# A decoder layer on eight cores: all gathered v rows added by TensorE, mixer and compression moved ahead in the front

**Profiler page.** How to read it: one execution, slowest core, us unless ns; L and a number is a source line. 1 busy time by engine, 2 the same in 40 slices (tenths; PEclk the granted TensorE clock), 3 DMA queues, 4 the chain that set the end, 5 groups by cost and what they waited for, 6 DMA issues and landing times.

```text
span 325.4 us, 3312 instructions; the slowest of 8 cores (315.7 to 325.4 us)
## 1 busy us (share of the span) xinstructions
PE 187.8 (58%) x1055; PEld 88.9 (27%) x1055; DVE 197.0 (61%) x454; ACT 63.6 (20%) x161; POOL 97.6 (30%) x95
## 2 busy tenths in 40 slices
PE   7799999599989499240339340233440440444891
PEld 2244767398436255000004100000000000010230
DVE  2463706722133878888887788888764765764603
ACT  4344115513312302221101021100000000000310
POOL 0008941000000770432046621056414414581000
PEclk9789999879999956966557955575556556558598
DMA  8999979999970499999999999999999999999901
GB/s 196 322 321 292 314 194 283 324 341 333 346 283 2 150 294 322 341 346 342 344 341 341 345 338 343 303 348 338 339 342 344 345 334 342 344 335 309 369 13 32
DMA packets 17508, 96.35 MB, mean 296 GB/s; under 512 B 3880, under 2 KB 4137, under 8 KB 7124
## 3 DMA queue, kind: packets, MB, share of 16 engines
q0 software_dynamic: 9808, 67.11, 60.7%
q1 hardware_dynamic: 7030, 27.90, 26.7%
q10 hardware_dynamic: 654, 1.14, 1.5%
HBM read 95.61 MB, written 0.28 MB: 295 GB/s over the span
## 4 chain that ended last, share of the span: by engine, by line
PE 37%; DMA 26%; DVE 22%; issue 5%; POOL 3%; ACT 3%; DVEq 3%; ACTq 0%; POOLq 0%
DMA c<-in_uv,picks 23%; DVE c L803 9%; PE bank L1244 5%; DVE c L825 4%; PE bank L949 3%; PE bank L951 3%; PE bank L950 3%; PE bank L1201 3%; POOL c L920 3%; PE bank L1016 3%; DMA c<-in_onehot 3%; PE bank L1156 2%; PE bank L956 2%; PE bank L1041 1%; PE bank L1105 1%
## 5 line engine op out<-in xcount | busy, mean ns | idle before, releaser
L920 POOL DMA_INDIRECT ab<-in_uv,picks x40 | 44.8, 1121 | 123.4 <-DVE picks L744 55.9
L1244 PE MATMUL bank<-ab,c 128*64 128x512 f32 x96 | 37.2, 916 | 70.7 <-ACT c L522 70.7
L803 DVE CUSTOM_DVE_ANT_0 c<-ab,cmp_in 128x1024 f32<-128x1024 f32 x44 | 53.9, 1225 | 21.7 <-DMA ab<-in_uv,picks 14.5
L1244 PE MATMUL bank<-c 128*64 128x512 f32 x48 | 20.4, 983 | 43.5 <-ACT c L522 43.5
L1244 PEld LDWEIGHTS bank<-ab,c 128*64 128x64 f32 x96 | 8.0, 189 | 95.7 <-ACT c L522 83.2
L803 DVE CUSTOM_DVE_ANT_0 c<-c,cmp_in 128x1024 f32<-128x1024 f32 x20 | 24.5, 1225 | 11.7 <-DMA c<-in_uv,picks 8.5
L920 POOL DMA_INDIRECT c<-in_uv,picks x20 | 20.5, 1026 | 34.1 <-PE bank L1244 29.8
L515 ACT ACTIVATE picks<-picks 128x4 f32<-128x4 f32 x16 | 3.3, 206 | 121.4 <-DVEq L805 121.4
L825 DVE SCALAR_TENSOR_TENSOR c<-ab,picks,c 128x1024 f32<-128x1024 f32 x19 | 24.4, 1284 | 2.6 <-issue 0.5
L1244 PEld LDWEIGHTS bank<-c 128*64 128x64 f32 x48 | 4.0, 201 | 56.5 <-ACT c L522 50.6
L1201 PE MATMUL bank<-c,kT 128*64 128x256 f32 x128 | 18.5, 454 | 0.0
(11 more groups left out here) (194 smaller groups left out, 318.8 us busy)
## 6 DMA issues: line engine op xcount, KB each, us to landing
c<-in_units SPq DMA_DIRECT2D x20, 1024.0 KB, 19.2
ab<-in_first SPq DMA_DIRECT2D x8, 512.0 KB, 11.4
ab<-in_units SPq DMA_DIRECT2D x1, 1024.0 KB, 17.9
bias<-bias_line ACTq DMA_DIRECT2D x2, 512.0 KB, 19.0
ab<-in_uv,picks POOLq DMA_INDIRECT x49, 21.3
pack_bt<-in_pack_b SPq DMA_DIRECT2D x1, 466.0 KB, 14.1
own<-in_xown SPq DMA_DIRECT2D x1, 320.0 KB, 15.0
c<-in_uv,picks POOLq DMA_INDIRECT x20, 24.6
```

The source lines that it names most:

```text
L803: nc.vector.tensor_tensor_reduce(out=junk, in0=slot(n)[:, 0], in1=h, scale=1.0, scalar=0.0, op0=ALU.mult, op1=ALU.add, accum_out=dot[:, i, ...
L920: pool.indirect_dma_start(out=slot(n).rearrange("p a d -> p (a d)"), out_offset=None, in_=uv, in_offset=bass.IndirectOffsetOnAxis(ap=first ...
L1244: done = mm(bank[FFN_BANK][rows(half)], diag[:, (at - 1) % DIAGS], slot(n)[:, 1, cols], start=False, stop=(i, k) == LAST)
```

**Old kernel.**

| | us |
|---|---|
| median of 3 runs | 323.61 (323.46 to 324.28) |
| the profiled execution, its own time | 327.22 |
| span of its slowest core (core 1) | 325.4 |
| spans of all cores | 315.7 to 325.4 |
| PE / DVE / ACT / POOL busy | 187.8 / 197.0 / 63.6 / 97.6 |
| bytes moved | 96.35 MB, mean 296 GB/s |

**Task.**

```
proj = x @ w_in                       # q, kc, vc, kslc, vslc, kwin, vwin, gates, z
k_cmp, v_cmp = compress(kc), compress(vc)    # gelu(blocks @ w1) @ w2
nsa = g0 * attn(q, k_cmp, v_cmp) + g1 * attn(q, kslc, vslc) + g2 * attn(q, kwin, vwin)
pool = (window_mean(z) - z) @ pool_w * pool_scale        # windows 2, 4, 8, 16
h = layer_norm(ALPHA * x + concat(nsa, pool) @ w_out)
# PEER: 8 heads, each the best 16 of 128 x 128 experts by product keys
s1, s2 = (h @ wq) . subkeys ; eid, score = best 16 of top16(s1) + top16(s2)
a = softmax(score) * gelu(h . u[eid])                    # 128 numbers per token
out = layer_norm(ALPHA * h + sum_k a_k * v[eid_k])
```

**Modification.**

- `by_dve` is false for every row, so PE adds all 64; `acc`, `add_rows` and `add_summed` are gone. ACT writes a diagonal for all 64.
- In i = 3 the last batch of four becomes two pairs, k = 12, 13 and k = 14, 15, each with its own gelu, weights and diagonals (`batches`, `span`, `batch_of`).
- Warming matmuls: 13 for 10 at the start; in i = 3 two behind each row with k of 4 to 7, one behind k = 8 to 10, six behind k = 11.
- Front, DVE: `rescale(1)` and the copy of the mixer rows come ahead of `scores(6)`; the second mixer copy ahead of `rescale(2)`; `hidden_rows(0)` ahead of the tile copies.
- Front, PE: mixer transposes and `compress(0)` come ahead of `transposes(0)`; the rest is interleaved anew.
- Front, ACT: the Gelu table load ahead of `copy_pT(0)`; `copy_pT(2)` and `(4)` behind the first gelu; one more `chunk_high` ahead of the bias line's DMA, one more `chunk_low` ahead of its copy on DVE.

```diff
-KEEP_WARM_FIRST, KEEP_WARM = 10, (5, 4, 8, 2)
+KEEP_WARM_FIRST, KEEP_WARM = 13, (2, 4, 8, 2)
...
+    def span(i, b):
+        start = BATCH * b if b < BATCHES else LAST_PAIR
+        return start, LAST_PAIR if i == HG - 1 and b == BATCHES - 1 else min(start + BATCH, TOPK)
+    def batch_of(i, k):
+        return BATCHES if i == HG - 1 and k >= LAST_PAIR else k // BATCH
     def by_dve(i, k):
-        return k % 2 == 1 and not (i == HG - 1 and k >= TOPK - 2 * BATCH)
+        return False
...
 ACT
-        for c in range(3):
+        for c in range(4):
             chunk_high(c)
         act.wait_ge(frev_sb, 1)
...
         v_out(1)
+        nc.scalar.activation(root_t[:], eps_t[:], ACTF.Gelu)
         copy_pT(0)
-        copy_pT(2)
-        nc.scalar.activation(root_t[:], eps_t[:], ACTF.Gelu)
...
             done.then_inc(hid_done, 1)
-            copy_pT(2 * kv + 4)
+            for s in (2, 4) if kv == 0 else (6,):
+                copy_pT(s)
 DVE
+        chunk_low(2)
         dve.wait_ge(frev_ps, 1)
...
         rescale(0)
+        rescale(1)
+        dve.wait_ge(z_done, 1)
+        nc.vector.tensor_copy(z_rows, bank[Z_BANK][:, 0:2 * P]).then_inc(z_evac, 1)
         scores(6)
         scores(7)
-        rescale(1)
-        rescale(2)
-        rescale(3)
-        dve.wait_ge(z_done, 1)
-        nc.vector.tensor_copy(z_rows, bank[Z_BANK][:, 0:2 * P]).then_inc(z_evac, 1)
-        copy_pT(1)
         dve.wait_ge(zT_ps, 1)
         nc.vector.tensor_copy(
...
+        rescale(2)
+        rescale(3)
+        hidden_rows(0)
+        copy_pT(1)
         copy_pT(3)
-        hidden_rows(0)
         copy_pT(5)
         hidden_rows(1)
...
                 dots(i, b)
                 weights(i, b)
-                add_rows(i, b)
 PE
         scores(7)
-        transposes(0)
-        transposes(1)
-        transposes(2)
-        transposes(3)
         pe.wait_ge(z_evac, 1)
...
         compress(0)
+        transposes(0)
+        transposes(1)
+        hidden_columns(0)
+        transposes(2)
+        transposes(3)
+        pe.wait_ge(zT_evac, 1)
+        compress(1)
         transposes(4)
         transposes(5)
-        hidden_columns(0)
-        pe.wait_ge(zT_evac, 1)
-        compress(1)
         transposes(6)
...
-                if (i, k) == (HG - 1, TOPK - 2 * BATCH):
-                    add_summed()
                 add_row(i, k)
                 if i == HG - 1 and TOPK // 4 <= k < TOPK - BATCH:
-                    warm(KEEP_WARM[0] if k < TOPK - 2 * BATCH else 5 if k < TOPK - BATCH - 1 else 14, LATE_WARM_BANK)
+                    warm(KEEP_WARM[0] if k < TOPK - 2 * BATCH else 1 if k < TOPK - BATCH - 1 else 6, LATE_WARM_BANK)
```

More of the change, by code:

```diff
@@ L70 @@
 BATCHES = TOPK // BATCH
+LAST_PAIR = TOPK - BATCH // 2
 AB_SLOTS, SLOTS = 8, 12
@@ L131, in layer @@
     late = c1[:].rearrange("p s d -> p (s d)").bitcast(F32)
-    junk, acc = late[:, 0:D], late[:, D:2 * D]
+    junk = late[:, 0:D]
     ln2_t = late[:, 2 * D:3 * D].rearrange("p (a d) -> p a d", a=2)
@@ L288, in w_parts, with batches @@
         return [key_w[:, c, part, n * P:(n + 1) * P] for part in range(2)]
+    def batches(i):
+        return range(BATCHES + (i == HG - 1))
+    def span(i, b):
[3 more added lines that the diff above has]
+        return BATCHES if i == HG - 1 and k >= LAST_PAIR else k // BATCH
     def by_dve(i, k):
-        return k % 2 == 1 and not (i == HG - 1 and k >= TOPK - 2 * BATCH)
+        return False
     def used(i, k):
@@ L403, in _ @@
         act.dma_start(frev_d, frev).then_inc(frev_out, 16)
-        for c in range(3, KC - 1):
+        for c in range(4, KC - 1):
             chunk_high(c)
@@ L512, in weights @@
         def weights(i, b):
-            four = slice(BATCH * b, BATCH * (b + 1))
-            act.wait_ge(dot_done, TOPK * i + BATCH * (b + 1))
+            four = slice(*span(i, b))
+            act.wait_ge(dot_done, TOPK * i + span(i, b)[1])
             nc.scalar.activation(gelu[:, i, four], dot[:, i, four], ACTF.Gelu).then_inc(gelu_done, 1)
             act.wait_ge(weight_done, BATCHES * i + b + 1)
-            for k in (k for k in range(BATCH * b, BATCH * (b + 1)) if not by_dve(i, k)):
+            for k in (k for k in range(*span(i, b)) if not by_dve(i, k)):
                 n = used(i, k)[1] - 1
@@ L538, in _ @@
         for i in range(HG):
-            for b in range(BATCHES):
+            for b in batches(i):
                 if b == BATCHES // 2 and i + 2 < HG:
@@ L571, in _ @@
         nc.vector.tensor_copy(frev[:, FREV // 2:], bank[7][0:HEADS, 0:FREV // 2]).then_inc(frev_sb, 1)
-        for c in range(2, KC):
+        for c in range(3, KC):
             chunk_low(c)
@@ L798, in dots @@
         def dots(i, b):
-            for k in range(BATCH * b, BATCH * (b + 1)):
+            for k in range(*span(i, b)):
                 n = TOPK * i + k
@@ L816, in weights @@
             dve.drain().then_inc(weight_done, 1)
[L818 to L827, removed]
         def last_indices():
@@ L1236, in add_row @@
             n = TOPK * i + k
-            pe.wait_ge(diag_done, BATCHES * i + k // BATCH + 1)
+            pe.wait_ge(diag_done, BATCHES * i + batch_of(i, k) + 1)
             if (i, k) != LAST:
@@ L1246, in add_row @@
             done.then_inc(ffn_done if (i, k) == LAST else v_pe, 1)
[L1248 to L1252, removed]
         pe.wait_ge(h_done, 2)
```

**Predicted.** The prediction took the gathers to pace the expert stage, with gains only before the first gather and in the tail: 5.1 + 3.6 = 8.7 us off the median of 323.61 gives 314.9 us, range 311.0 to 320.0.

**Outcome.** Faster: a run takes 3.0% less time than it did.

Median 314.06 us of 4 runs (312.73 to 315.68) against 323.94 us before (4 runs, 323.46 to 324.54): ratio 0.9696, 95% interval 0.9635 to 0.9757, 9.9 us less. The profiled execution took 312.73 us, 14.5 less than the one of before.

What follows compares the result with a forecast made beforehand.

Steps and rivals of the forecast that it cites:

- The front's waits and clock: Between scores(7) and the mixer transposes: PE's waits for DVE and the clock's fall go, 5.5 us on core 1, 4.6 on core 2.
- the joints: Front, tile transposes, copies and hidden_rows(1) around the compress groups: small delays between engines, 0.2 us allowed.
- No engine is late next: Front, after the new order: the forecast checked DVE, ACT and PE for the next lateness and found only small delays, 0.2 us.
- The start: Three more warming matmuls before the first chunk: taken as 0, with bounds of -3.4 and +0.4 us.
- the wait for the bias line's input: Start: a later PE wait, said to precede the slow stretch and to stay, so the start was taken as 0.
- The expert stage: From the first gather on: paced by the gathers, so moving additions from DVE to PE costs 0.
- The cover of the queue: Expert stage: queued gathers hide 13 us of late slots; with it gone, 4.4 us a time.
- The tail: From k = 8 to the end of k = 15: PE is late because of 29 fillers; fewer gain 3.6 us.
- The rival of a cold tail: Tail: with most fillers gone the clock stays low, the time is 320.9 us; chance 0.09.
- The sign "fillers of 1 us in all before k = 12": Tail on a core of the new profile: fillers before k = 12 were to take 1 us in all.

Runs made afterwards that it cites:

- e1: The kernel before with only the new DVE, ACT and PE order between scores(5) and the pool mixer: 318.9 and 319.6 us beside 324.5 to 326.5.
- e2: The kernel before with 13 instead of 10 warming matmuls at the start: 324.7 and 326.2 us beside 324.5 to 326.5.
- e5: The changed kernel with 10 warming matmuls at the start, as before: ratio to the kernel before 0.9753.
- c1: The changed kernel run again without any edit: ratio to the kernel before 0.9698.
- e4: The changed kernel with DVE adding the odd v rows again, as before: ratio to the kernel before 0.9717.
- e10: The changed kernel with sixteen fillers behind every v row of i = 1 and 2: ratio to the kernel before 0.9825.
- e3: The kernel before with only the new, smaller numbers of fillers in i = 3: ratio to the kernel before 0.9866.
- e8: The changed kernel with the old numbers of fillers in i = 3: slowest of cores 0 to 3 took 316.9 us in the median.
- e7: The changed kernel without any filler in i = 3: slowest of cores 0 to 3 took 312.8 us.
- e6: The changed kernel with the last batch of four in one piece, as before: slowest of cores 0 to 3 took 313.5 us.
- e12: The changed kernel with 16 warming matmuls at the start: slowest of cores 0 to 3 took 313.1 us in the median.

**Why the prediction was right, and where not.**

Forecast 314.9 us, measured 314.06; gain 8.7 forecast, 9.9 measured.

- **The front's waits and clock**, forecast 5.5 us on core 1 and 4.6 on core 2: measured 6.0 and 5.1 (all cores have 13.1). The mechanism is shown by e1, and its two parts by core 4 of e2: 3.5 us of waits, forecast 3.44, and the rest the clock. The term was 0.5 us too small: PE's wait for the copy is 0.1 as said, but the mixer transposes too came to full clock (0.44 instead of 0.69), and the 0.2 us allowed for the joints was not needed. No engine is late next: the tile transposes follow compress(0) at once.
- **The start**, forecast 0 with -3.4 as a bound: this step failed. I took the slow stretch of core 1 for the work of the wait for the bias line's input, which stays. The runs show that three more matmuls are enough for the clock to stay up on nearly every core (3 of 72 low against 17 of 32), and that this wait does not stay: on core 1 of the kernel before it is 2.08 us, on the other 111 cores of the fourteen profiles 1.28 us at the most. Core 1 had two holes in PE's work, ahead of the first chunk and ahead of the bias line, and the second was the one I looked at:

```profile
6.42 0.38 PE L949 MATMUL bank<-ab,c 128*128 128x512 f16 x1 [1.18 <-DVE ab L556]
...
11.26 1.84 PE L962 MATMUL bank<-c 33*8 33x288 f32 x4 [2.08 <-DMA c<-in_onehot]
```

The three matmuls lie ahead of the first, and shorten it: 1.71 us in the mean of the 32 cores with ten, 0.87 in that of the 72 with thirteen. All twelve falls of the clock in the start, over all profiles, come in an idle time of PE of 2.04 to 2.77 us or up to 1.4 us after its end, and idle times that long stand on 16 of the 32 cores and on 6 of the 72 (they are not always followed by a fall). The other eight low cores, all with ten, had a clock that came up late (9.8 to 13.7 us), three of them without such a hole. On core 1 it was the second hole that the fall at 11.6 us followed, so that its 4.0 us are in part the luck of two executions, and not shown to be the three matmuls' work. The mean core's scores(0) comes 1.4 us earlier, and in a ratio of its own (e5 against c1) the start is not clear of noise.
- **The expert stage**, forecast 0: right, by e4. The cover of the queue was right too: e10 forecast 3 to 9 us, measured 4.8 from the first gather to the last row and a ratio 1.3% higher. The stage itself came out 0.5 us longer in the mean core (194.6 to 195.1), which no run explains.
- **The tail**, forecast 3.6 us: 3.4 on the slowest core, 3.2 in the mean; e3 and e8 show the fillers as its cause. The rival of a cold tail fell: with a filler after each row, and even with none (e7), the clock rose where it did before. The Trainium skill's rule (TensorE: Matmul & The Clock Gate, Part 1: The HAM clock gate), that the gate goes by how busy the array has been, agrees: v rows keep it as busy as fillers do, and the full-clock stretch from 297.2 us follows 5.66 busy of 5.70 us. The sign "fillers of 1 us in all before k = 12" did not fit the forecast's own sum, which has 1.9 us for the nine; they took 2.2.
- The pairs cost nothing visible and bring at most 0.5 us (e6).

On the mean core of the two profiles the parts are 1.4 us of start, 5.3 of middle, 3.2 of tail and -0.5 of stage, some 9.5 in all, beside the 9.9 measured on the slowest. The forecast had 0, 5.1, 3.6 and 0. So the mechanism was right in the middle, the stage and the tail, but that the sum came within 1 us is partly luck: the missing start is half balanced by the tail and the stage. Between the two profiled executions it was 9.1 against 14.5.

**What to carry to other kernels.**

Look at what paces each stage before moving work between engines: 36 us of DVE work vanished here and the time did not notice, while a new order in the front, with a copy of 0.42 us put ahead of two scores, was worth some 5 us. Filler matmuls are work like any other, and where real matmuls stand behind them they only delay those; ahead of the first real matmul, where nothing waits, three more cost nothing. The slowest of eight cores decides, so an edit that takes away a chance event on single cores may be worth more than its mean; here that was not measured clear of noise. And a wait that one core of eight shows may be chance: look at the others before you build a term on it.

**What was not expected of the hardware.**

The granted clock had a third value, 0.81. It is absent from the profiles of the kernel before, the changed one, e1 and e4; e2 has it on cores 0 and 1 and e3 on cores 6 and 7, in pieces from 173 us on. From c1 on most cores show it, in one or more stretches from about 15 us on, 15 to 65 us in all ahead of the expert stage (core 1 of c1 below), while PE is busy throughout. The work is slower there: compress(0) takes 4.43 us where it takes 3.71 at 1.00, and scores(0) comes up to 6 us later.

```profile
18.50:25.00 6.50, 6.50 (x26) 2.54 (x24) 1.81 (x3) 1.52 (x3) 1.59 (x2) 0.81 1.01 325
```

The two cores of a pair (0 and 1, 2 and 3, and so on) show it for the same length there, to 0.1 us. In the last group, e6 to e8 and e12, it is 0 to 15 us on cores 0 to 3 and 50 to 65 us on cores 4 to 7, and those end later (in e6 317.7 to 319.8 us against 309.6 to 312.9). No run here shows what brings it. The kernel before took longer in the later groups too, from 323.9 to 326.4 and 328.5 us in the median, and 331.4 to 333.9 in the last group, on another chip; no trace of it is kept there, so that this value is the reason is not shown. So times are compared within a group only, and across groups the ratios.
